# Hybrid decoder step on eight cores: the convolution's last rows through four buffers, with waits for their own chunks

## The diff under test

Steps of G write to four buffers in turn instead of one: fso, the free space behind it in AR, and the two halves of xt2 (a block's input, last used for the sample block). Each copy now waits for the store four steps back, and each buffer has a semaphore of its own. The transposes on PE wait for the last convolution step that writes one of their own four chunks, no longer for the last one of all. The strings of steps are the same.

```diff
@@ -521,6 +521,7 @@
     fso = AR[:, 6448:7472].bitcast(F32)[0:32, :]
+    fout = [fso, AR[:, 7472:8496].bitcast(F32)[0:32, :]] + [xt2[0:32, k * 512:(k + 1) * 512] for k in range(2)]
@@ -2755,7 +2756,10 @@
     HIST = [(t, j) for t in range(2) for j in range(11)]
     fo_dve = Ticks(sem("fo_dve"), HIST)
-    fo_dma = Ticks(sem("fo_dma"), HIST, 16)
+    fo_dma = [t.again(HIST[k::4]) for k, t in enumerate((kp_dma, vp_dma, rec_dma, x_dma))]
+
+    def chunks_last(j):
+        return (2 * j + 1, 1) if j < 5 else (10, 1) if j == 5 else (2 * j - 10, 3)
@@ -2870,9 +2874,9 @@
         def hist_out():
-            for t, j in HIST:
+            for x, (t, j) in enumerate(HIST):
                 sp.wait_ge(*fo_dve.at(t, j))
-                sp.dma_start(out=(o["fcp"], o["fcs"])[t][:, j * 512:(j + 1) * 512], in_=fso[0:(2, 32)[t], :]).then_inc(*fo_dma.tick(t, j))
+                sp.dma_start(out=(o["fcp"], o["fcs"])[t][:, j * 512:(j + 1) * 512], in_=fout[x % 4][0:(2, 32)[t], :]).then_inc(*fo_dma[x % 4].tick(t, j))
                 yield
@@ -2970,9 +2974,9 @@
                 if t == 0:
-                    pe.wait_ge(*cv_dve.at("fo", 10, 3))
+                    pe.wait_ge(*cv_dve.at("fo", *chunks_last(j)))
                 else:
-                    pe.wait_ge(*cv_pool.at("f", 10, 3))
+                    pe.wait_ge(*cv_pool.at("f", *chunks_last(j)))
@@ -3154,13 +3158,16 @@
         def hist_out():
             for x, (t, j) in enumerate(HIST):
                 ncol = (2, 32)[t]
-                if x:
-                    dve.wait_ge(*fo_dma.at(*HIST[x - 1]))
-                else:
+                if x >= 4:
+                    dve.wait_ge(*fo_dma[x % 4].at(*HIST[x - 4]))
+                elif x == 0:
                     dve.wait_ge(*fi_act.at(10))
+                elif x >= 2:
+                    dve.wait_ge(*bo_dma["A"].at(NOUT))
+                    dve.wait_ge(*blk_pool["A"].at("h", NOUT, 1))
                 g = fbank("g", t, j)
                 dve.wait_ge(*g.ready())
-                dve.tensor_copy(out=fso[0:ncol, :], in_=g.ap[0:ncol, :]).then_inc(*fo_dve.tick(t, j))
+                dve.tensor_copy(out=fout[x % 4][0:ncol, :], in_=g.ap[0:ncol, :]).then_inc(*fo_dve.tick(t, j))
                 yield
```

More of the change, by code:

```diff
@@ L3217, in ffn_pool @@
         return {"A": block("A"), "K": block("K"), "H": block("H"), "C": conv(), "S": silu(), "O": out()}
-    FINAL = [ksm_dma, vsm_dma, spo_dma, brow_dma, kp_dma, vp_dma, sps_dma, dcp_dma, dcs_dma, wdnd_dma, mxs_dma, hx_dma, hm_dma, gt1_dma, sc2_dma, sh2_dma, gt2_dma, taps_dma, xr_dma, fi_dma, fo_dma, wout_dma]
+    FINAL = [ksm_dma, vsm_dma, spo_dma, brow_dma, kp_dma, vp_dma, sps_dma, dcp_dma, dcs_dma, wdnd_dma, mxs_dma, hx_dma, hm_dma, gt1_dma, sc2_dma, sh2_dma, gt2_dma, taps_dma, xr_dma, fi_dma, wout_dma] + fo_dma
     FINAL += s8s_dma + kv_dma + y_dma + wup_dma + wdn_dma[0] + wdn_dma[1] + [t for d_ in (bx_dma, bm_dma, bo_dma) for t in d_.values()]
```

## The program it belongs to

```python
def causal_dwconv(x, buf, w):
    width = w.shape[0]
    t = x.shape[1]
    xp = jnp.concatenate([buf.astype(x.dtype), x], axis=1)
    y = w[0] * xp[:, 0:t]
    for i in range(1, width):
        y = y + w[i] * xp[:, i:i + t]
    return y, xp[:, t:]
...
    h2 = rms_norm(x, g_ffn_norm) * (1.0 + sc2) + sh2
    up, new_ffn_buf = causal_dwconv(h2 @ w_up, ffn_buf, w_ffn_conv)
    u, gate = jnp.split(up, 2, axis=-1)
    x = x + gt2 * ((jax.nn.silu(gate) * u) @ w_down)
    return x, k, v, s_new.astype(s0.dtype), new_dn_buf, new_ffn_buf
```

## Where the time went without the edit

| | before |
|---|---|
| median of 3 runs | 2751.49 us |
| the profiled execution | 2738.71 us |
| its span on core 4, the slowest | 2737.2 us |
| spans of the 8 cores | 2691.1 to 2737.2 us |
| PE busy | 2226.2 us, 81% |
| ACT busy | 1945.1 us, 71% |
| DVE busy | 1792.9 us, 66% |
| POOL busy | 994.7 us, 36% |
| chain from 2600 us on: stores of fcs, of fcp | 17.8%, 9.5% |

### Profiler output for the unedited kernel

One profiled execution on the slowest core, in us unless ns is written; L12 is line 12 of the kernel. 1 busy time (PEld: TensorE's weight loads), 2 busy tenths in 40 slices (PEclk: granted clock), 3 DMA queues, 4 the chain that ended last, 5 costly groups with the idle time before them and its releaser, 6 DMA issues.

```text
span 2737.2 us, 66063 instructions; the slowest of 8 cores (2691.1 to 2737.2 us)
## 1 busy us (share of the span) xinstructions
PE 2226.2 (81%) x25210; PEld 1576.8 (58%) x25523; DVE 1792.9 (66%) x4327; ACT 1945.1 (71%) x3762; POOL 994.7 (36%) x887
## 2 busy tenths in 40 slices
PE   2557979889799688788778988867789999999875
PEld 1335656567576466466546656654456666666652
DVE  3566777777767666576566666634467767877783
ACT  0333767788797788688678878856688888876561
POOL 2244443423443434333343432232323333433452
PEclk8788999999899999999889999977899999999997
DMA  9676532313787879888988765499634554444535
GB/s 156 117 151 141 99 83 57 101 33 102 140 144 153 158 135 166 156 155 138 167 152 142 154 140 136 123 165 170 139 116 129 164 157 128 127 131 125 155 97 165
DMA packets 383481, 367.12 MB, mean 134 GB/s; under 512 B 167780, under 2 KB 336156, under 8 KB 382991
## 3 DMA queue, kind: packets, MB, share of 16 engines
q1 hardware_dynamic: 313423, 256.42, 36.3%
q0 software_dynamic: 69744, 106.46, 26.4%
HBM read 385.79 MB, written 55.66 MB: 161 GB/s over the span
## 4 chain that ended last, share of the span: by engine, by line
PE 40%; DMA 19%; ACT 16%; DVE 11%; issue 7%; POOL 3%; SPq 2%; another core or an unknown queue 1%; DVEq 0%; POOLq 0%; ACTq 0%
PE z L156 20%; PE pt L156 13%; ACT AR L156 7%; PE po L156 7%; DMA wide<-cache_k,s_idx 5%; DMA wide<-wide 5%; ACT early L156 2%; DVE early L156 2%; DVE C L156 2%; DVE AR L156 2%; SPq L156 2%; DMA early<-w_ada 2%; ACT E L156 1%; ACT C L156 1%; DMA kp<-knf 1%
## 5 line engine op out<-in xcount | busy, mean ns | idle before, releaser
L156 ACT ACTIVATE AR<-z 128x1024 bf16<-128x1024 f32 (+2 forms) x604 | 583.9, 967 | 211.5 <-PE z L156 194.8
L156 PE MATMUL z<-AR,cbf 128*128 128x512 bf16 (+1 forms) x942 | 267.2, 393 | 81.7 <-ACT AR L156 62.1
L156 ACT ACTIVATE AR<-AR 128x1024 bf16<-128x1024 bf16 (+3 forms) x299 | 305.8, 1023 | 13.2 <-DVE AR L156 10.4
L156 DVE TENSOR_TENSOR AR<-AR 128x1024 bf16<-128x1024 bf16 x256 | 198.2, 774 | 128.0 <-ACT AR L156 124.8
L156 POOL TENSOR_TENSOR E<-E,C 128x512 f32<-128x512 f32 (+1 forms) x99 | 121.5, 1227 | 284.6 <-ACT E L156 284.6
L156 PE MATMUL z<-QTa,AR 128*128 128x256 bf16 (+1 forms) x1152 | 178.7, 280 | 42.2 <-ACT AR L156 32.8
L156 DVE SCALAR_TENSOR_TENSOR C<-z,wfc,C 128x256 f32<-128x256 f32 x338 | 160.1, 481 | 54.4 <-ACT C L156 48.8
L156 PEld LDWEIGHTS z<-AR,cbf 128*128 128x128 bf16 x1120 | 100.3, 100 | 160.4 <-ACT AR L156 68.9
L156 PEld LDWEIGHTS z<-QTa,AR 128*128 128x128 bf16 x1152 | 102.3, 100 | 85.4 <-issue 55.2
L156 ACT ACTIVATE early<-early 128x1024 f32<-128x1024 f32 (+1 forms) x144 | 141.8, 985 | 13.0 <-DVE early L156 12.4
L156 POOL DMA_INDIRECT wide<-cache_k,s_idx x64 | 65.9, 1030 | 227.0 <-DMA wide<-wide 190.8
(11 more groups left out here) (685 smaller groups left out, 6150.3 us busy)
## 6 DMA issues: line engine op xcount, KB each, us to landing
AR<-krec SPq DMA_DIRECT2D x288, 192.0 KB
wdn<-wdnd SPq DMA_DIRECT2D x198, 256.0 KB, 3.4
xt<-xp SPq DMA_DIRECT2D x47, 512.0 KB, 4.5
krec<-rec SPq DMA_DIRECT2D x32, 384.0 KB
xr<-x1d SPq DMA_DIRECT2D x34, 256.0 KB, 3.9
wide<-w_ada POOLq DMA_DIRECT2D x16, 512.0 KB, 7.7
x1d<-xt SPq DMA_DIRECT2D x16, 512.0 KB, 3.2
yp<-yo SPq DMA_DIRECT2D x32, 256.0 KB, 2.8
```

Source lines behind the costliest of these rows:

```text
L156: ins = make(*a, **kw)
```

## Forecast, written ahead of the run

VectorE's store waits in the last 80 us, 36.4 us, were the ceiling, with the ring of weight loads as second limit. Gains of 7 + 10 + 8 = 25 us took 2751.5 to 2726.5 us, range 2718 to 2741.

## On the chip

Change in run time: -0.49%.

| | before | after |
|---|---|---|
| median of 18 runs each, same chips | 2742.31 us | 2728.36 us |
| ratio, 95% interval | | 0.9951 [0.9929, 0.9972] |
| the profiled execution | 2738.71 us | 2736.31 us |
| its span, slowest core | 2737.2 us (core 4) | 2734.8 us (core 1) |

The ratio stands for a gain of 13.4 us (7.7 to 19.5); it leaves out slow runs, in which the cores of one die had a lower clock, and so isn't the ratio of the medians. The two profiled executions differ by less, because the work ahead of the end varies from run to run and core to core. The end itself does not vary much, so all that follows measures it: the tail, from the first copy of prompt rows on DVE to the end of a core's span, on all 8 cores. Times of the tail are medians of the 8 cores; each stretch has its own median, so they need not add up exactly.

The account below looks back on a forecast made before the run.

Parts of the forecast that it names:

- these waits would bring little: Transposes on PE: own-chunk waits should bring little, as PE reaches the first prompt transposes without a wait, order kept.
- Step 1: From first prompt-row copy to first sample-row copy: nearly all of 7.6 us of store waits returns, 7 us.
- the 7.6 us in which DVE waited for stores: VectorE's waits for stores of the prompt rows before the change, 7.6 us of the 36.4 us ceiling.
- Step 2: From first sample-row copy to last output product: 10 us back, not 25, as weight loads limit it.
- a chain of three loads of w_down in a ring of three buffers: Tiles 4, 7 and 10 share one buffer: three rounds take 13 us, about 15 us with way in and out.
- the 25 us between these points: First sample-row copy at 2696.29 to last output product at 2721.30, 25.0 us before the change.
- the time of a load: Each round of the weight-load ring: about 3.4 us of load, plus 1 us of issue and matmul.
- Step 3: Five copies behind the last output product: four follow at 0.68 us, the fifth waits for one store; 8 us back.
- The slower side: Stores in flight slow the last 16 weight loads twofold: 54 us added, about 2781 us; slower by over 1%, chance 0.04.

## Review

### Why the prediction was right in its range and twice too high in its size

The forecast was no change beyond 1%, most likely 25 us less, 2726.5 us, range 2718 to 2741. Measured: 2728.4 us, ratio 0.9951 [0.9929, 0.9972], a gain of 13.4 us. The median lies close to the forecast in part because the kernel before had a median of 2742.3 us over the 18 runs of the comparison, 9 us below the 2751.5 from which the forecast subtracted. That is luck: the same 25 us taken from 2742.3 give 2717.3, just below the range. The size of the gain was put too high, and 25 us lie outside the measured 7.7 to 19.5.

**Main cause.** VectorE's (DVE's) copies of the convolution's last rows no longer wait for the store before them: these waits were 36.4 us on the slowest core before and are 1.5 us after. With the four buffers alone the kernel took 0.9937 [0.9907, 0.9968] of the time before, and the tail, from the first copy of prompt rows to the end, was 62.1 us; with the full change it is 61.9 and before it was 77.4. With the own-chunk waits alone the ratio was 1.0003 [0.9981, 1.0025] and the tail 77.0. That these waits would bring little was forecast, because PE's first transposes already ran without a wait and the order was kept; that held. The first sample transpose did wait before, 0.79 and 0.91 us on two of the 8 cores, and with the own-chunk waits alone it still waited 0.44 to 0.64 us on four.

**Step 1, up to the first sample-row copy: 7 us forecast, 4.8 measured.** The step took the 7.6 us in which DVE waited for stores as time that returns in full. Part of it ran beside other waits. Before (core 4), between two prompt-row copies:

```profile
2672.14 0.68 DVE L156 COPY AR<-z 2x512 f32<-2x512 f32 x1 [2.17 <-DMA fcp<-AR]
2674.23 0.74 DVE L156 SCALAR_TENSOR_TENSOR C<-AR,wfc,C 128x128 f32<-128x128 f32 x2 [1.41 <-POOL AR L156]
2674.88 0.67 DVE L156 COPY AR<-z 2x512 f32<-2x512 f32 x1
```

and after (core 1), the same three steps:

```profile
2682.39 0.67 DVE L156 COPY AR<-z 2x512 f32<-2x512 f32 x1
2685.46 1.13 DVE L156 SCALAR_TENSOR_TENSOR C<-AR,wfc,C 128x128 f32<-128x128 f32 x2 [2.40 <-ACT C L156]
2686.51 0.67 DVE L156 COPY AR<-z 2x512 f32<-2x512 f32 x1
```

The wait of 2.17 us for the store is gone, but a wait of 2.40 us for ACT stands where 1.41 us for POOL stood. ACT in turn waits for up-projection matmuls (z<-h2T), which stand on PE behind five pairs of down-projection matmuls (wdn), and these start only after the copy ahead of this place. PE before, then after:

```profile
2669.58 0.60 PE L156 MATMUL z<-wdn,A 128*128 128x512 bf16 x2 [0.89 <-DVE AR L156]
...
2672.88 0.62 PE L156 MATMUL z<-h2T,wup 128*128 128x128 bf16 x8 [0.96 <-DVE AR L156]
```

```profile
2681.95 0.60 PE L156 MATMUL z<-wdn,A 128*128 128x512 bf16 x2 [0.75 <-DVE xt L156]
...
2684.12 0.61 PE L156 MATMUL z<-h2T,wup 128*128 128x128 bf16 x8
```

From the copy ahead of this place (2668.85 before, 2681.22 after) to the last one shown it was 6.03 us before and is 5.29: of 2.17 us, 0.74 came back. In the next 10 us it was the same: of two waits for stores, 1.37 and 0.72 us, 0.31 came back, as DVE's waits for POOL and ACT there grew from 1.29 to 3.03 us.

**Step 2, from the first sample-row copy to the second sample output: 10 us forecast, about 4 measured (17.1 + 9.1 before, 12.9 + 9.3 after). This is the step that failed most.** It said that behind the waits for stores stands a chain of three loads of w_down in a ring of three buffers, so that not all of the 25 us between these points return, and this mechanism was right in the main: on the slowest core the chain is that one, and on four of the 8 cores its first link is a load for the output instead. The term that failed is the time of a load, taken as the median of the whole kernel, 3.4 us. On the slowest core of the changed kernel the three loads took 5.48, 5.85 and 4.29 us, 15.6 us for the 10.2 forecast. All three are issued close behind a store and a load of the output, 256 KB each; the middle one also behind 512 KB of the sample block's gate. About the same bytes now move in a shorter time: the DMA engines were busy 77% of this stretch and moved 232 GB/s, where before it was 63% and 188 GB/s (medians of 8 cores). The forecast had no term for that. Taking the gate's load out of this place gave 2.2 us (tail 59.7), halving the weight loads 1.9 us (60.0), both 4.8 us (57.1). With the halved loads alone, 128 KB issued behind the gate still took 6.17 us on one core and 5.8 as the median of 8, for 6.2 with 256 KB; with the gate's load early, 256 KB took 4.6. So more of its time came from what was ahead of it than from its own bytes. Whether those bytes held it in the queue or shared the DMA engines with it, no run separates.

The Trainium skill, page "DMA: Bandwidth & Descriptors", section "Queues, rings and completion order", says that on each DMA engine the descriptors of a queue are consumed in ring order. The 6.17 us of that 128 KB load agree with this; no run put it in another queue.

**The new wait that was not foreseen.** The gate's load is issued only behind the store of the last prompt output, and DVE now waits 9.85 us for it, once. It is issued no later than before (6.2 us behind the first sample-row copy on the slowest core, 6.3 before), but the waits for stores no longer cover it: DVE stood ready 3.7 us before its issue. It looks like the price of the change and is mostly not: with the gate there early, the first sample output came 5.8 us sooner and the end 2.2 us sooner, because the second output still had to wait for the weight loads.

**Step 3, behind the second output: 8 us forecast, 7.3 measured.** Five copies in 4.6 us instead of 11.8, the last with one wait of 1.51 us for a store four steps back. This step held.

**The slower side.** It was said that stores in flight together could hold back the weight loads, up to 54 us more. The kernel did not get slower, and with sample-row stores of 4 KB instead of 64 KB the stretch up to the second output stayed at 22.4 us. The bytes of the stores are refuted as a cause of the small gain.

The steps 4.8 + 4 + 7.3 make 16.1 us as medians of stretches, the whole tail 15.5; the comparison of whole runs, 13.4 (7.7 to 19.5), agrees. What stays open is how much the order of steps costs: the weight loads stand in one sequence with the output loads and stores, and a kernel with them moved ahead was not tried. Nor was one with two or three buffers.

### What to carry to other kernels

A wait for a buffer's store at the head of a step is worth what remains after the next limit of each stretch; find that limit for each stretch apart, since here one stretch gave 7.3 of its 8 us and another 4 of 10. Price a transfer at the end of a kernel by what is issued just ahead of it and by how busy the DMA engines are there, not by the kernel's median: three loads took 15.6 us for 10.2. A long wait that appears after a change is not yet a cost: 9.85 us of it were worth 2.2.

### What was not expected of the hardware

Half the bytes did not make a load short: 128 KB issued 1.2 us behind a load of 512 KB took 6.17 us on one core, while 256 KB at the same place without that load ahead took 3.75 us. Over the cores the medians are 5.8 and 4.6 us.
